# TensorE's expert rows in a loop over steps, with fixed places for v rows and ten places for u rows

### What does this kernel compute?

```python
def peer(xn, w_q, keys1, keys2, u, v):
    ...                                       # per token: 8 heads, 16 experts each, by product keys
    def block(args):                          # 128 tokens
        xb, eb, gb = args
        ub = jnp.take(u, eb, axis=0)          # u rows of the chosen experts, 1024 floats each
        hb = jax.nn.gelu(jnp.einsum('tkd,td->tk', ub, xb), approximate=False)
        vb = jnp.take(v, eb, axis=0)          # v rows of the same experts
        return jnp.einsum('tk,tkd->td', gb * hb, vb)
```

### Which lines change?

TensorE's rows are written as a loop over pairs of steps: eight steps of the first token tile as four passes, six of the second as three, with the last two steps written out. Inside the loop the counts that it waits for are worked out from the loop's register. As a pass must find its rows at the same addresses, a v row's place now depends only on its number in the step (16 places), and u rows go round ten places, after the first 18 have also used the others. PSUM is cleared by a product with zeros instead of by the first row's start flag.

```diff
+LOOP_STEPS = 2
+LOOP_ROWS = sum(len(on_tensor(step)) for step in range(LOOP_STEPS))
+LOOPED = (PK_HEADS, PK_HEADS - LOOP_STEPS)
...
-OPENING = [*range(18), *range(8), *range(18, 22), *range(8, 14), *range(22, 26)]
-ROUND = [*range(14, 18), *range(8), *range(18, 22), *range(8, 14), *range(22, 26)]
-SLOT_OF = [(OPENING + ROUND * len(ROWS))[k] for k in range(len(ROWS))]
+U_PLACES = [*range(10)]
+V_PLACES = [*range(18, 22), *range(10, 18), *range(22, 26)]
+OPENING = 18
+
+
+def place_of(table, step, n):
+
+    if table == "v":
+        return V_PLACES[n]
+    k = step * BURST + n
+    return k if k < OPENING else U_PLACES[(k - OPENING) % len(U_PLACES)]
+
+
+SLOT_OF = [place_of(*row) for row in ROWS]
...
-                made = 0
-                for s in range(STEPS):
-                    t = s // PK_HEADS
-                    if s == PK_HEADS:
-                        pe.wait_ge(S["row_used"], ROWS_USED * i + ROW_AFTER["u", s - 1, BURST - 1][1])
+                def mix_rows(s, r=None, last=False):
+
                     for k, n in enumerate(on_tensor(s)):
-                        made += 1
-                        pe.wait_ge(S["diag_made"], ROWS_MIXED * i + made)
+                        made = ROWS_MIXED * i + ROW_AFTER["v", s, n][1]
+                        pe.wait_ge(S["diag_made"], made if r is None else r * LOOP_ROWS + made)
                         row = ROW_NUMBER["v", s, n]
-                        await_row(pe, ph, row)
-                        first = s % PK_HEADS == 0 and k == 0
-                        last = s % PK_HEADS == PK_HEADS - 1 and k == len(on_tensor(s)) - 1
+                        slot, loads = row_loads(i, row)
+                        pe.wait_ge(row_in[slot], 16 * loads if r is None else r * (16 * LOOP_STEPS) + 16 * loads)
                         for h in range(2):
-                            ins = mm(acc[t][h][:, :], pk_diag[:, s % 2, k],
-                                     row_at(ph, row)[:, h * 512:(h + 1) * 512], start=first, stop=last,
-                                     skip_group_check=True)
+                            ins = mm(acc[s // PK_HEADS][h][:, :], pk_diag[:, s % 2, k],
+                                     row_at(ph, row)[:, h * 512:(h + 1) * 512], start=False,
+                                     stop=last and k == len(on_tensor(s)) - 1, skip_group_check=True)
                         ins.then_inc(S["row_mixed"], 1)
+
+                for t, looped in enumerate(LOOPED):
+                    s0 = t * PK_HEADS
+                    if t > 0:
+                        pe.wait_ge(S["row_used"], ROWS_USED * i + ROW_AFTER["u", s0 - 1, BURST - 1][1])
+                    for h in range(2):
+                        mm(acc[t][h][:, :], zeros_tok[:, 0:P], xT[:, 0:2].rearrange("p c t -> p (c t)"),
+                           start=True, stop=False, skip_group_check=True)
+                    with pe.Fori(0, looped // LOOP_STEPS) as r:
+                        for s in range(s0, s0 + LOOP_STEPS):
+                            mix_rows(s, r)
+                    for s in range(s0 + looped, s0 + PK_HEADS):
+                        mix_rows(s, None, s == s0 + PK_HEADS - 1)
```

### What does the profiler show before the change?

How to read it: one execution, slowest core, us unless ns; L and a number is a source line. 1 busy time by engine, 2 the same in 40 slices (tenths; PEclk the granted TensorE clock), 3 DMA queues, 4 the chain that set the end, 5 groups by cost and what they waited for, 6 DMA issues and landing times.

```text
span 3876.1 us, 41778 instructions
## 1 busy us (share of the span) xinstructions
PE 3197.7 (82%) x15104; PEld 2320.4 (60%) x15104; DVE 2512.3 (65%) x4584; ACT 1236.1 (32%) x1913; POOL 1038.0 (27%) x1133
## 2 busy tenths in 40 slices
PE   8999999999999999999999875655567985555456
PEld 7897888968887688888886652222224672222122
DVE  6655676666765667664664566767664566676675
ACT  5445444444442445444443221111111212111110
POOL 2000000000000000000000166666663046666666
PEclk9999999999999999999999987777778997777778
DMA  6634555535554456562563489999998288999998
GB/s 215 208 124 147 196 192 186 186 115 182 182 195 150 141 165 200 169 219 85 180 218 131 164 316 366 374 372 370 371 369 300 72 325 339 370 369 373 378 361 335
DMA packets 413641, 940.79 MB, mean 243 GB/s; under 512 B 24688, under 2 KB 209552, under 8 KB 413472
## 3 DMA queue, kind: packets, MB, share of 16 engines
q0 software_dynamic: 150800, 547.19, 37.2%
q1 hardware_dynamic: 260784, 389.57, 29.7%
q10 hardware_dynamic: 1888, 1.84, 0.1%
HBM read 937.45 MB, written 1.05 MB: 242 GB/s over the span
## 4 chain that ended last, share of the span: by engine, by line
PE 59%; DVE 21%; another core or an unknown queue 8%; issue 8%; POOL 3%; DMA 1%; ACT 1%; DVEq 0%; POOLq 0%; ACTq 0%; SPq 0%
PE pair L1007 16%; PE pair L1013 8%; DVE wide_ring L2593 6%; PE pair L776 5%; PE pair L777 5%; PE pair L778 5%; PE pair L849 4%; PE pair L870 4%; DVE pair L2633 3%; DVE arena L2593 2%; PE pair L1401 2%; POOL wide_ring L2778 2%; PE pair L857 2%; DVE deep_ring L2593 1%
## 5 line engine op out<-in xcount | busy, mean ns | idle before, releaser
L1441 PE MATMUL pair<-wide_ring,arena 128*128 128x512 f32 x912 | 472.0, 664 | 366.4 <-issue 232.4
L1842 DVE TENSOR_TENSOR wide_lo<-wide_ring,wide_hi 128x2048 fp32r<-128x2048 f32 x212 | 486.0, 2293 | 393.4 <-ACT wide_hi L1536 392.2
L2753 POOL TENSOR_TENSOR small<-small,minus_half 128x1 f32<-128x1 f32 (+2 forms) x31 | 25.1, 811 | 2302.3 <-DVE small L1999 1606.3
L1007 PE MATMUL pair<-x_both,wide_hi 128*128 128x512 f32 x2688 | 639.8, 390 | 0.0
L1441 PEld LDWEIGHTS pair<-wide_ring,arena 128*128 128x128 f32 x912 | 187.0, 212 | 637.7 <-issue 519.4
L1007 PEld LDWEIGHTS pair<-x_both,wide_hi 128*128 128x128 f32 x2688 | 498.5, 188 | 99.5
L1536 ACT ACTIVATE wide_hi<-wide_ring 128x2048 fp32r<-128x2048 f32 x212 | 404.4, 1912 | 456.2 <-DMA wide_ring<-in_ffn_w_gate_up 304.8
L2593 DVE CUSTOM_DVE_ANT_0 wide_ring<-wide_ring,pair 128x1024 f32<-128x1024 f32 x306 | 369.2, 1213 | 34.0 <-issue 25.1
L1013 PEld LDWEIGHTS pair<-x_both,wide_lo 128*128 128x128 f32 x2688 | 344.6, 191 | 13.1
L1013 PE MATMUL pair<-x_both,wide_lo 128*128 128x256 f32 x2688 | 348.7, 283 | 0.0
L2778 POOL DMA_INDIRECT wide_ring<-in_peer_v,pk_idx x318 | 307.4, 967 | 148.4 <-issue 93.2
(11 more groups left out here) (372 smaller groups left out, 5528.4 us busy)
## 6 DMA issues: line engine op xcount, KB each, us to landing
wide_ring<-in_ffn_w_gate_up SPq DMA_DIRECT2D x174, 1024.0 KB, 9.6
deep_ring<-in_ffn_w_down SPq DMA_DIRECT2D x88, 1024.0 KB, 5.0
wide_ring<-in_sb_w_qkv SPq DMA_DIRECT2D x12, 2048.0 KB, 12.6
wide_ring<-in_w_in SPq DMA_DIRECT2D x12, 2048.0 KB, 9.9
wide_ring<-in_moba_w_qkv SPq DMA_DIRECT2D x6, 2048.0 KB, 12.1
wide_ring<-in_peer_w_q SPq DMA_DIRECT2D x6, 2048.0 KB, 10.0
deep_ring<-in_sb_w_o SPq DMA_DIRECT2D x8, 1024.0 KB, 7.6
deep_ring<-in_w_out SPq DMA_DIRECT2D x8, 1024.0 KB, 7.5
```

Source lines behind the costliest of these rows:

```text
L1007: mm(work[2 * j + u][:, 0:2 * TOK], wide_hi[:, split_at(ph, j), k, u], x_both[:, k].rearrange("p a t -> p (a t)"), start=k == 0, stop=Fals ...
L1441: ins = mm(acc[t][h][:, :], pk_diag[:, s % 2, k], row_at(ph, row)[:, h * 512:(h + 1) * 512], start=first, stop=last, skip_group_check=True)
L1842: V.tensor_tensor(wide_lo[:, split_at(ph, j)], half_panel(ph, wide_ring[:, slot], j), wide_hi[:, split_at(ph, j)].bitcast(F32), ALU.subtra ...
```

### What were the times without the change?

| | before |
|---|---|
| time, median of 3 | 3737.55 us |
| span of the profiled execution | 3876.1 us |
| instructions in it | 41778 |
| TensorE busy | 3197.7 us (82%) |
| VectorE busy | 2512.3 us (65%) |
| GpSimd busy | 1038.0 us (27%) |
| instruction queues q8 and q14 | 99 and 70 packets, 1.62 and 0.57 MB |
| chain that ended last | PE 59%, DVE 21%, unknown queue 8%, issue 8%, POOL 3% |

### What did the forecast say?

Transfers were taken to set the expert stage's pace, DMA engines 98% busy. Loop savings lay off the path and the places cost about nothing, some microseconds either way over 32 steps: 3736 us, range 3705 to 3768 us.

### Faster or slower?

The kernel now needs 0.51% more time.

The changed kernel takes 3755.03 us (3751.41 to 3761.09, four runs) against 3737.78 us before: a ratio of 1.0051, 95% interval 1.0038 to 1.0063. It is 17 us slower.

The account below looks back on a forecast made before the run.

Parts of the forecast that it names:

- Taking TensorE's rows into a loop costs and gains nothing: Expert stage: TensorE waits 22.10 us in a step for coefficients, so register counting, jumps and clearing products cost nothing that shows.
- Ten u places bind, since GpSimd issues in order: A step's slow part: with ten u places GpSimd stops up to 6 x 1.24 = 7.4 us earlier than before.
- The twenty rows that ten u places allow are more than VectorE needs, so the transfers catch up: Within a step: 20 rows are 28 us of transfers, above the fast part's 17 us, so VectorE finds its rows landed.
- The adverse case is one gather lost in each of 32 steps, 40 us: Expert steps: fewer u places empty the DMA queues for one more gather per step, giving 3778 us; slower had chance 0.30.
- The transfers dip to 267 GB/s in each step, as VectorE stands still for 4.84 us at a time: Within a step: transfers run at 410 GB/s, then dip to 267 while GpSimd waits 3.09 us for a place, after VectorE's halts.

### Why was the prediction wrong?

The prediction put the sum at about nothing, 3736 us. The 3755 us lie inside its range of 3705 to 3768 us, but the range was wide enough for a gain as well as a loss, and the cost came from a place that the prediction had not looked at. Its steps, in short, are judged below the main cause.

**The main cause.** The kernel became 17 us slower because ten places for u rows stop the gathers in the opening of each of the two expert layers, the first 100 us from the first gather. VectorE waits 12.3 us there for its first coefficients, before and after alike. With one ring of 26 places GpSimd has put in 48 gathers when the places run out, and stops 2.7, 1.1 and 0.7 us; with ten u places it stops 3.6 us after 32 gathers and 9.8 us after 40. Its 49th gather is issued 62.8 us after the first before and 73.2 us after, 10.4 us later, which is about the eight gathers of 1.24 us each that no longer fit ahead of VectorE's wait. Everything behind is transfers at 409 GB/s, and what the DMA engines miss is not made up: the first 100 us of the two layers moved 383 and 382 GB/s before and 342 and 344 after, which is 19 us of transfers at 409 GB/s, and from its first gather to the last v row that VectorE adds a layer took 668.5 and 668.8 us before and 678.2 and 677.9 us after, 18.8 us more in all. With the places alone changed and TensorE's program as it was, the kernel took 3755.6 us, the whole loss. With thirteen places for each kind it took 3734.7 us, no loss that shows.

The time followed the opening in every variant. "Coefficients later" means that VectorE asks for a layer's first coefficients three dots later; "four places lent" that u rows 31 to 34 take the places of the step's last four v rows. GB/s are the means of the two layers' first 100 us (windows that begin up to 0.9 us before the first gather, which is worth about 1 us); the estimate is 2 x 100 us times the difference from before, divided by 409 GB/s; "two layers" is the time from the first gather to the last v row that VectorE adds, in both layers of one profiled execution, against before.

| variant | stops in one opening, us | GB/s in the opening | estimate, us | two layers, us | measured against before, us |
|---|---|---|---|---|---|
| before, coefficients later | none | 392.5 | -5 | -2.9 | -4 |
| before | 2.7, 1.1, 0.7 | 382.5 | 0 | 0 | 0 |
| thirteen places each | 5.2 | 378.5 | +2 | +2.0 | 0 |
| changed, coefficients later | 3.6, 3.2 | 370 | +6 | +6.1 | +10 |
| changed | 3.6, 9.8 | 343 | +19 | +18.8 | +17 |
| places alone | 3.6, 9.8 | 343.5 | +19 | +18.4 | +21 |
| changed, four places lent | 3.6, 14.5 | 324.5 | +28 | +26.6 | +31 |

Of the changed kernel with later coefficients the estimate and the length of the two layers leave some 4 us open; its measured loss has an interval of 7 to 14 us. Part of the 4 us may lie behind the layers: from the issue of the last store to the end of the span 7.2 us pass in each of the four profiles with ten u places, and 4.7 or 4.8 us in each of the four without. What takes these 2.5 us is open.

**Taking TensorE's rows into a loop costs and gains nothing: right, as far as can be seen.** The same places with and without the loop took 3755.0 and 3755.6 us, 17 and 21 us above the kernel before as timed beside each, with intervals of 14 to 24 and 15 to 27 us.

**Ten u places bind, since GpSimd issues in order: right.** The prediction had the stop up to 7.4 us earlier, for six rows. In the opening it is eight rows: of the 26 that the ring let in ahead of VectorE's next dot, 14 are u rows there, and ten u rows come with eight v rows.

**The twenty rows that ten u places allow are more than VectorE needs, so the transfers catch up: this step failed.** It was argued for a step in the middle of the stage, and there it holds: 409 GB/s before and after. The opening was not looked at. There VectorE's wait for its first coefficients is longer than ten places can bridge, and no slack follows in which to catch up. The term was put at about nothing; it is 17 us.

**The adverse case is one gather lost in each of 32 steps, 40 us: the right mechanism in the wrong place.** The loss comes twice, about 9 us each, and not in the steps.

**The transfers dip to 267 GB/s in each step, as VectorE stands still for 4.84 us at a time: this step failed too.** It was read from an execution of 3876.1 us, 138 us longer than the timed ones. The same kernel profiled again spanned 3733.8 us and moved 409 GB/s in its steps; those dips were that execution's own. They made the stage look as if it had about a tenth to spare in which to catch up. A profile 138 us off the timed runs was a reason to doubt its rows, not only their sum.

One thing that looks like a cost is none. At the end of a layer, too, GpSimd stops for v places, up to 4.04 us at a time, but the transfers go on at 409 to 410 GB/s through it. The last gather is issued at 3716.97 us, and the DMA engines keep their rate long after it (windows of the changed kernel):

```profile
3715.00:3720.00 5.00, 3.79 (x9) 1.32 (x8) 2.57 (x2) 3.45 (x12) 2.37 (x3) 1.00 1.03 410
3720.00:3725.00 5.00, 3.79 (x9) 1.24 (x9) 2.57 (x2) 0.00 (x0) 0.00 (x0) 1.00 1.03 410
3725.00:3730.00 5.00, 3.88 (x9) 1.32 (x10) 2.57 (x2) 0.00 (x0) 0.00 (x0) 1.00 0.41 166
```

The Trainium skill says under "Perfetto Trace Analysis", in the section "DMA Instruction — SWDGE (GPSIMD)", that such an instruction's end in the profile is the end of writing descriptors, not of moving data. The trace agrees: GpSimd is idle from 3720 us on, with 410 GB/s still moving.

### What carries over to other kernels?

When a buffer is divided among two kinds of transfers, look for the longest wait of each consumer, above all at the start of a stage, and count how many transfers can be issued before the places of either kind run out. Where the rest of the stage has no slack, as here at 409 GB/s, the time in which the queues run empty stays in the total: here 19 us of missing transfers made the two layers 18.8 us longer. And take a second profile before you reason from a first one that spans some per cent more than the timed runs.

### What did the runs show of the hardware?

Two executions of one and the same program spanned 3876.1 and 3733.8 us. In the longer, VectorE stood still in the expert stage before operations that waited for nothing visible; the waits of that execution, from 2400 to 2700 us (what waited, for what: us in all, times, longest):

```profile
DVE pk_v L2537 <- remote: 12.5, 4, 4.7
DVE pk_if L2542 <- remote: 12.0, 4, 5.5
DVE pk_i L2532 <- remote: 9.3, 2, 4.9
```

In the other, VectorE's waits in the same stretch are only for u rows to land:

```profile
DVE wide_ring L2593 <- DMA wide_ring<-in_peer_u,pk_idx: 44.7, 47, 2.2
DVE arena L2593 <- DMA arena<-in_peer_u,pk_idx: 17.4, 18, 2.2
DVE deep_ring L2593 <- DMA deep_ring<-in_peer_u,pk_idx: 9.3, 12, 1.3
```

What held VectorE up in the longer one stays open; no run here repeated it.

The gathers run at 409 to 410 GB/s for hundreds of microseconds. The Trainium skill, "DMA: Bandwidth & Descriptors", section "Specifications", puts one core's half of the HBM bandwidth that two cores share at about 358 GB/s, and the ceiling of the fabric at 435. This kernel, on one core, measured above the first and below the second; no run here has a second core at work.
